# The causal mask of diagonal score tiles: set on the probabilities by GpSimd instead of added in PSUM by TensorE

### Which function is being tuned?

```python
s = jnp.einsum('bqhd,bkhd->bhqk', qi, k, preferred_element_type=jnp.float32) * scale
s = jnp.where(kpos[None, :] <= qpos[:, None], s, -jnp.inf)
p = jax.nn.softmax(s, axis=-1)
return jnp.einsum('bhqk,bkhd->bqhd', p.astype(v.dtype), v)   # 8 heads, 2048 positions
```

### What does the change do?

The mask matmul and its constant go. GpSimd sets the part of each diagonal square with key after query to zero in PT, after the exponential, with one `affine_select` per key tile (128 in all), and the V matmuls of a diagonal unit wait for them. GpSimd's later entries (a scaling of the gate bias, the loads zg0 and zg1) come behind all the selects.

```diff
-    maskb = A.tile(BF16, 128)
+    def n_diag(u):
+
+        return sum(1 for p, c, hh, k in UN[:u + 1] if k >= 2 * c)
...
         e.wait_ge(g_gcon, 1)
         rotate(3)
+
+        for u, (p, c, hh, k2) in enumerate(UN):
+            if k2 >= 2 * c:
+                e.wait_ge(*drained(("S", u)))
+                for m in range(2):
+                    n0 = 128 * (2 * k2 + m - 4 * c)
+                    blk = PT[u % NPT][:, m, n0:n0 + 128]
+                    engine.affine_select(out=blk, in_=blk, pattern=[[1, 128]], compare_op=ALU.is_ge, fill=0.0, base=0, channel_multiplier=-1).then_inc(g_sel, 1)
         e.wait_ge(d_gla, 32)
         engine.tensor_scalar(out=nbg_t, in0=nbg_t, scalar1=-1.0, scalar2=None, op0=ALU.mult).then_inc(g_gcon, 1)
         load_slot("zg0")
...
-                    mm = engine.matmul(bank(b + m)[:, n0:512], lhsT=Kall[0:96, i, kt * 128:(kt + 1) * 128], rhs=Qall[0:96, i, c * 512 + n0:(c + 1) * 512], start=True, stop=(j < 0))
-                    if j >= 0:
-                        mm = engine.matmul(bank(b + m)[:, n0:n0 + 128], lhsT=ident_b, rhs=maskb, start=False, stop=True)
+                    mm = engine.matmul(bank(b + m)[:, n0:512], lhsT=Kall[0:96, i, kt * 128:(kt + 1) * 128], rhs=Qall[0:96, i, c * 512 + n0:(c + 1) * 512], start=True, stop=True)
...
                 evacuated(("S", u))
+                if n_diag(u) > n_diag(u - 1):
+                    e.wait_ge(g_sel, 2 * n_diag(u))
...
-        TS(out=maskb, in0=iota_i, scalar1=0, scalar2=-30000.0, op0=ALU.is_lt, op1=ALU.mult).then_inc(v_const, 1)
```

More of the change, by code:

```diff
@@ L456, in build_program @@
     wsm = r3(slots[1][:, 2048:3072], 8)
-    g_const, v_const, g_vones, g_gcon = sem("g_const"), sem("v_const"), sem("g_vones"), sem("g_gcon")
+    g_const, v_const, g_vones, g_gcon, g_sel = sem("g_const"), sem("v_const"), sem("g_vones"), sem("g_gcon"), sem("g_sel")
     d_xs = [sem(f"d_xs{i}") for i in range(NXB)]
@@ L959, in act_program @@
             engine.activation(out=rep[idx].rearrange("p (t h f) -> p t h f", t=NT, h=8), in_=src, func=AF.Sin).then_inc(a_sin, 1)
-        e.wait_ge(v_const, 4)
+        e.wait_ge(v_const, 3)
         e.wait_ge(g_const, 23)
```

### What does the profiler show before the change?

How to read it: one execution, slowest core, us unless ns; L and a number is a source line. 1 busy time by engine, 2 the same in 40 slices (tenths; PEclk the granted TensorE clock), 3 DMA queues, 4 the chain that set the end, 5 groups by cost and what they waited for, 6 DMA issues and landing times.

```text
span 793.0 us, 12488 instructions; the slowest of 8 cores (786.3 to 793.0 us)
## 1 busy us (share of the span) xinstructions
PE 727.4 (92%) x3888; PEld 354.8 (45%) x3888; DVE 406.8 (51%) x646; ACT 444.1 (56%) x814; POOL 111.7 (14%) x146
## 2 busy tenths in 40 slices
PE   1588888999999999999999999899999999999996
PEld 0334433544444444443335666544444444444442
DVE  4568866535525422256665888732222333333676
ACT  4667637888878888856676777632222211111544
POOL 3063424000000000000001333315100310000000
PEclk9889989999999999999999999999999999999999
DMA  9933626200000000070014000387630300000696
GB/s 174 206 106 109 79 42 102 41 1 15 1 14 1 1 2 1 1 107 0 1 20 88 1 2 2 55 162 130 107 54 1 54 1 0 1 1 1 200 301 242
DMA packets 31391, 48.10 MB, mean 61 GB/s; under 512 B 6608, under 2 KB 23888, under 8 KB 31328
## 3 DMA queue, kind: packets, MB, share of 16 engines
q0 software_dynamic: 22000, 19.47, 17.3%
q1 hardware_dynamic: 9328, 27.84, 11.6%
HBM read 56.80 MB, written 8.39 MB: 82 GB/s over the span
## 4 chain that ended last, share of the span: by engine, by line
PE 79%; ACT 7%; issue 5%; DVE 3%; DMA 3%; POOL 1%; ACTq 0%; DVEq 0%; POOLq 0%
PE psum L930 14%; PE psum L859 9%; PE psum L940 7%; PE psum L925 7%; PE psum L843 7%; PE psum L813 6%; PE psum L831 6%; PE psum L750 6%; PE psum L919 4%; PE psum L717 3%; DMA arena<-w_ukv 2%; PE psum L850 2%; ACT arena L1013 1%; POOL arena L616 1%; ACT arena L976 1%
## 5 line engine op out<-in xcount | busy, mean ns | idle before, releaser
L1013 ACT ACTIVATE arena<-psum 128x1024 bf16<-128x1024 f32 (+1 forms) x160 | 145.6, 935 | 31.2 <-PE psum L813 16.8
L1103 ACT ACTIVATE arena<-psum 128x512 f32<-128x512 f32 x64 | 38.2, 597 | 156.7 <-PE psum L930 156.7
L930 PE MATMUL psum<-arena 128*128 128x512 bf16 x512 | 121.0, 379 | 0.0
L813 PE MATMUL psum<-arena 96*128 96x512 bf16 (+1 forms) x320 | 89.1, 347 | 4.0 <-ACT arena L1013 3.5
L859 PE MATMUL psum<-arena 128*128 128x512 bf16 x384 | 89.0, 379 | 1.3 <-ACT arena L1069 1.3
L831 PE MATMUL psum<-arena 128*128 128x512 bf16 (+1 forms) x320 | 84.7, 346 | 3.9 <-DVE arena L1253 3.6
L930 PEld LDWEIGHTS psum<-arena 128*128 128x128 bf16 x512 | 50.1, 98 | 60.4
L750 PE MATMUL psum<-arena 128*128 128x512 bf16 x256 | 74.0, 378 | 0.4 <-DVE arena L1183 0.4
L925 PE MATMUL psum<-arena 128*128 128x512 bf16 x256 | 60.5, 379 | 0.0
L843 PE MATMUL psum<-arena 128*128 128x512 bf16 x256 | 58.2, 380 | 0.0
L1343 DVE SCALAR_TENSOR_TENSOR arena<-arena,psum 128x512 bf16<-128x512 f32 x32 | 22.0, 687 | 68.9 <-ACT arena L1103 68.9
(11 more groups left out here) (146 smaller groups left out, 1129.6 us busy)
## 6 DMA issues: line engine op xcount, KB each, us to landing
arena<-x SPq DMA_DIRECT2D x32, 512.0 KB, 6.6
arena<-w_in POOLq DMA_DIRECT2D x11, 1024.0 KB, 11.1
out<-arena SPq DMA_DIRECT2D x16, 512.0 KB, 3.7
arena<-w_proj_gla POOLq DMA_DIRECT2D x2, 1024.0 KB, 15.6
arena<-w_out POOLq DMA_DIRECT2D x2, 1024.0 KB, 10.4
arena<-w_proj_mla POOLq DMA_DIRECT2D x1, 1024.0 KB, 12.4
arena<-w_in POOLq DMA_DIRECT2D x3, 256.0 KB, 16.4
arena<-arena SPq DMA_DIRECT2D x12, 64.0 KB, 2.4
```

Of the source, the lines that this page charges most:

```text
L813: mm = engine.matmul(bank(b + m)[:, n0:512], lhsT=Kall[0:96, i, kt * 128:(kt + 1) * 128], rhs=Qall[0:96, i, c * 512 + n0:(c + 1) * 512], s ...
L930: mm = engine.matmul(bank(b), lhsT=wg[:, kc, cols], rhs=hT[:, kc, sl], start=(kc == 0), stop=(kc == 7))
L1013: engine.activation(out=PT[u % NPT][:, :, n0:512], in_=bank2(b)[:, :, n0:512], func=AF.Exp, scale=SCALE).then_inc(B.drained[b], 1)
L1103: engine.activation(out=yt[n % 2], in_=bank(b), func=AF.Tanh, scale=0.5).then_inc(B.drained[b], 1)
```

### What were the times without the change?

| | |
|---|---|
| median of 3 runs | 792.5 us (791.92 to 793.23) |
| the profiled execution | 794.51 us; span of its slowest core 793.0 us |
| TensorE matmuls busy | 727.4 us (92%) |
| ScalarE busy | 444.1 us (56%) |
| VectorE busy | 406.8 us (51%) |
| GpSimd busy | 111.7 us (14%) |
| chain that ended last | 79% TensorE, 7% ScalarE, 1% GpSimd |
| mask matmuls (L815) | 128, from 122.8 to 337.4 us |

### What did the forecast say?

The prediction took attention to be bound by TensorE, with ScalarE close behind. Mask matmuls removed -6.5, wait at the start +4.5, selects where ScalarE is late +1: -1 us, so 791.5 us, range 786.5 to 799.

### Did it help?

Run time went up by 0.52%.

The changed kernel takes 797.55 us (median), the kernel before, on the same chips, 793.23 us: a ratio of 1.0052, 95% interval 1.0032 to 1.0072. It is slower by 4.1 us; I had forecast 1 us faster.

The account below looks back on a forecast made before the run.

Parts of the forecast that it names:

- The wait itself: Start of attention: first V matmuls, behind the last rotary step and selects, start near 132.1 us instead of 126.99.
- The cost of the wait: Start of attention: of 5.1 us later V matmuls about 4.5 us stay, as some waits just behind are absorbed.
- The gain: Attention: 128 mask matmuls of 0.06 us leave TensorE, 7.7 us; 6.5 counted, part lost where ScalarE sets the pace.
- The selects elsewhere: Between exponential and V matmuls: 0.35 us each, fitting in mid-attention; 1 us in all where ScalarE is late.
- the room of 1.2 us: Mid-attention, from a diagonal unit's exponential ending to its V matmuls: 1.29 us, some 1.2 without the mask matmuls.
- The way to a slower kernel that I named: A select takes 0.55 us or more; 64 diagonal units each stall TensorE 0.1 to 0.2 us, giving 801 us.

### Why was the prediction wrong?

**The outcome.** The kernel became slower by 0.52% (0.32 to 0.72%), 4.1 us; I had forecast 1 us faster. The main cause is a single wait at the start of attention. The first unit of attention is on the diagonal, so its V matmuls now need GpSimd's selects, and those stood behind a memset, two load issues, a second memset and the last rotary step. TensorE stood still for 5.09 us, and behind the wait its clock was at the lower level for some us. From the first score matmul to the first matmul of the `qg` projection (the start, below) the kernel before takes 11.9 us; without mask matmuls and selects it takes 11.6; the changed one takes 19.0 on six of eight cores. Those 7.4 us outweigh everything else. With the first four units' selects moved ahead of that other work, nothing else changed, the kernel took 793.21 us against 794.13 for the kernel before (ratio 0.9989, 0.9974 to 1.0005).

**The wait itself: right.** I read that the first V matmuls would start 5.1 us later, from the end of the rotary step. They did, by 5.1 us (9.5 against 4.4 us after the first score matmul).

**The cost of the wait: the failed step.** I counted 4.5 us of it, on the ground that waits just behind would absorb some, and nothing for the clock. The start lost 7.4 us. With 22 useless matmuls put inside the wait, so that it was as long but TensorE busy, the granted clock stayed at 1.00, the start took 16.8 us in place of 19.0 and attention 217.8 us in place of 220.1: 2.1 to 2.3 us for the clock alone. What is left of the loss in that kernel's start, 5.3 us against the one without mask matmuls and selects, is as much as its first V matmuls come later, so none of the wait was absorbed there. And with only a wait of 4.5 us put into the kernel before, without any select, that kernel took 6.7 us more (0.85%). The Trainium skill, "TensorE: Matmul & The Clock Gate", section "What's actually happening", says that the array's clock is gated by how busy it has been, with 1.2 GHz as the idle state; the trace agrees, with a granted clock of 0.50 on all eight cores behind the wait and at 1.00 through it when it was filled. The trace of the kernel before is at 1.00 in this place, but it shows the fall a little earlier, ahead of attention. On its slowest core the granted clock is 0.57 from 100 to 104 us and 0.65 from 108 to 112 us, behind two waits that are shorter than the one forecast:

```profile
100.70 2.72 PE L724 MATMUL psum<-arena 128*128 128x512 bf16 x6 [2.37 <-POOL arena L616]
...
107.14 5.08 PE L717 MATMUL psum<-arena 128*128 128x512 bf16 x15 [2.08 <-ACT arena L976]
```

These matmuls take 0.45 and 0.34 us each, while the 22 useless ones at 1.00 took 4.91 us, 0.22 each. So the term could have been read from the trace, and the prediction had it at nothing without a reason.

**The gain: right in kind, too large.** I counted 6.5 us of the 7.7 that 128 mask matmuls at 0.06 us make. With them left out and nothing in their place the kernel took 5.0 us less (0.63%), 5.1 us in attention: about a third of the freed time did not come back. TensorE's longest groups of waits, for ScalarE and VectorE, grew by 1.6 us of these 2.6; the rest was not traced.

**The selects elsewhere: fitted, as said, and a little dearer at the edges.** A select takes 0.29 us (I had 0.35), and the room of 1.2 us in mid-attention was enough: one pair of heads with 16 diagonal units takes 52.68 us with selects and 52.56 us with no mask at all, against 53.82 before. I had 1 us for the whole. After the start the changed kernel needs 1.6 us more than the one with no mask (201.2 against 199.6). Half a microsecond of it is at the very end, where no other work hides the last selects: from the last score matmul to the last V matmul 1.9 us, with no mask 1.4. The starts of the same units' score matmuls in both kernels place most of the rest: some 0.5 us in the first pair of heads, 0.1 in each of the two middle ones, 0.3 in the last. The way to a slower kernel that I named, a select of 0.55 us and more, did not happen; the kernel is slower in another way.

**The sum.** Predicted -6.5 + 4.5 + 1 = -1. Measured in attention: -5.1 (no mask at all) + 7.4 (start) + 1.6 (rest) = +3.9 us. Each term missed towards slower, by 1.4, 2.9 and 0.6 us, the start by most.

A warning on reading waits. The waits of the changed kernel put 6.5 us, three waits, on the selects. The second, 1.09 us, is not theirs:

```profile
292.07 0.54 POOL L644 TENSOR_SCALAR_AFFINE_SELECT arena<-arena 128x128 bf16<-128x128 bf16 x2 [1.08 <-ACT arena L1024]
...
293.24 0.69 DVE L1263 TENSOR_TENSOR arena<-psum,arena 64x512 bf16<-64x512 f32 x1 [0.86 <-ACT arena L1041]
...
293.75 0.54 POOL L644 TENSOR_SCALAR_AFFINE_SELECT arena<-arena 128x128 bf16<-128x128 bf16 x2 [1.14 <-ACT arena L1024]
294.08 0.54 PE L842 MATMUL psum<-arena 128*128 128x512 bf16 x2 [1.09 <-POOL arena L644]
```

By the order of the code these V matmuls, the first of a block, need the selects of 292.07, long done, and the output bank that VectorE's scaling frees at 293.93. The selects of 293.75 belong to the next unit; they merely came last before the start.

### What carries over to other kernels?

When a step moves to an engine that works through its own list in order, ask what stands ahead of the first of the new entries, not only whether each fits its room: the steady state gained 1.1 us per pair of heads here, and one place in a queue cost 7.4. The queue also says how many entries to move: with four units' selects ahead of the rotary step, those of the next diagonal unit still waited behind it, for 0.6 us. Price a stall of TensorE of some microseconds above its length, by the slower matmuls behind it, and don't count on later waits to absorb it where the engine is the bottleneck. Freed TensorE time is worth less than its sum when the engines that feed it are close behind: here 5.1 of 7.7 us came back.

### What did the hardware show that I had not expected?

- TensorE's clock falls in the middle of a dense kernel. A wait of 5.1 us cost 2.1 to 2.3 us more in matmuls at the lower clock on six cores (1.4 to 1.7 us on two), and one of 4.5 us 1.6 to 2.4 us more (start longer by 6.1 to 6.9 us). Behind a shorter pair of waits, 1.58 and 0.25 us, the clock fell on five of eight cores and not on the other three; it cost 1.4 to 1.7 us of the start and 0.5 to 0.9 us of attention.
- Matmuls whose results nobody uses, put into the wait, kept the clock at its upper level and made attention 2.3 us shorter in the kernel with the wait.
- GpSimd's select of a 128x128 bf16 square takes 0.29 us, 0.25 from start to start, close to its iota of the same size (0.24 us).
